# Mixing 128-column with 64-column weight tiles in layer 1's plain blocks of an eight-core decoder trunk

### What does this kernel compute?

```python
for l in range(DEPTH):                                   # DEPTH 2, D_MODEL 1024, SEQ 512, FFN 2816
    mod = (c_act @ ada_w[l] + ada_b[l])[:, None, :]
    sh1, sc1, g1, sh2, sc2, g2 = jnp.split(mod, 6, axis=-1)
    h = rms_norm(x, norm1_w[l]) * (1 + sc1) + sh1
    proj = h @ w_in[l]
    q, k, v, z, gates = jnp.split(proj, [Q_END, K_END, V_END, Z_END], axis=-1)
    ...
    y_attn = sliding_window_attention(q, k, v, attn_sinks[l])
    y_sgu = spatial_gating(gelu(z), sgu_ln_w[l], sgu_ln_b[l], sgu_w[l], sgu_b[l])
    gate_a, gate_b = jnp.split(jax.nn.sigmoid(gates), 2, axis=-1)
    merged = gate_a * (y_sgu @ proj_a[l]) + gate_b * (y_attn @ proj_b[l])
    x = x + g1 * (merged @ w_out[l])
    h2 = rms_norm(x, norm2_w[l]) * (1 + sc2) + sh2
    x = x + g2 * conv_ffn(h2, w_gate[l], w_up[l], conv_w[l], conv_b[l], w_down[l])
return rms_norm(x, final_norm_w)
```

### What was edited?

The stationary width was 64 columns for every k-tile of layer 1's plain users. After the change it depends on the k-tile: the last three of eight k-tiles (in G only the last one) use two 128-column weight tiles instead of four 64-column ones. Layer 0 keeps 128 columns throughout. The values that are multiplied and the PSUM banks are the same.

```diff
+WIDE = ((DT, DT), (3, 1))
 HI_AHEAD, LO_AHEAD = 3, 2
...
             def plain(u, src, c0, n, ready, before):
 
-                width = HD if u.l else P
                 total = sum(blocks[b][3] for b in u.blocks)
...
                     for k in range(kt):
                         ready(done + k)
+                        width = P if k >= kt - WIDE[u.l][u.kind == "G"] else HD
                         for c in range(0, BC, width):
                             j, p0 = divmod(c, P)
                             ins = mm(PS[p0:p0 + width, 2 * u.slot + j, 0:n], WS[w_slot[b]][:, k, c:c + width],
```

### What does the profiler show before the change?

How to read it: one execution, slowest core, us unless ns; L and a number is a source line. 1 busy time by engine, 2 the same in 40 slices (tenths; PEclk the granted TensorE clock), 3 DMA queues, 4 the chain that set the end, 5 groups by cost and what they waited for, 6 DMA issues and landing times.

```text
span 679.2 us, 14604 instructions; the slowest of 8 cores (668.6 to 679.2 us)
## 1 busy us (share of the span) xinstructions
PE 584.7 (86%) x6220; PEld 555.0 (82%) x6220; DVE 412.3 (61%) x907; ACT 229.4 (34%) x481; POOL 15.5 (2%) x30
## 2 busy tenths in 40 slices
PE   0319999999999999699999899969979775799996
PEld 0119999989889999699999899959867675798895
DVE  1788746788778545978988699886445201422212
ACT  1437121134322001486676363463313200232211
POOL 0000001021000000000000000000001000000000
PEclk9959999999999999899999989979989989688887
DMA  8998999997899999467777999999699999799920
GB/s 210 340 347 286 342 291 343 329 291 248 255 324 341 346 321 336 180 217 255 249 266 241 264 344 342 323 347 350 233 315 345 338 341 323 265 317 337 353 111 16
DMA packets 36096, 197.38 MB, mean 291 GB/s; under 512 B 5056, under 2 KB 5440, under 8 KB 19520
## 3 DMA queue, kind: packets, MB, share of 16 engines
q1 hardware_dynamic: 35600, 195.89, 86.0%
q10 hardware_dynamic: 432, 0.56, 0.5%
HBM read 196.18 MB, written 0.26 MB: 289 GB/s over the span
## 4 chain that ended last, share of the span: by engine, by line
PE 80%; issue 5%; DMA 5%; DVE 4%; SPq 4%; ACT 1%; ACTq 0%; DVEq 0%
PE PS L665 35%; PE PS L645 14%; PE PS L683 7%; PE PS L646 6%; SPq L520 3%; DMA WS<-weights 3%; PE PS L749 3%; PE PS L750 3%; PE PS L751 3%; PE PS L591 3%; DMA ADA<-ada 2%; PE PS L618 2%; PE PS L762 2%; PE PS L602 1%; DVE WL L992 1%
## 5 line engine op out<-in xcount | busy, mean ns | idle before, releaser
L665 PE MATMUL PS<-HF,WS 128*64 128x66 f32 (+1 forms) x2240 | 155.3, 259 | 12.8 <-issue 10.4
L665 PEld LDWEIGHTS PS<-HF,WS 128*64 128x64 f32 (+1 forms) x2240 | 146.7, 160 | 23.8 <-issue 21.4
L1004 DVE CUSTOM_DVE_ANT_0 ADA<-ADA,COND 128x1024 f32<-128x1024 f32 x80 | 95.7, 1220 | 27.2 <-DMA ADA<-ada 26.9
L645 PE MATMUL PS<-H,WH 128*128 128x392 f32 x352 | 105.2, 370 | 4.4 <-DVE H L1068 4.4
L992 DVE TENSOR_TENSOR WL<-WS,WH 128x2048 fp32r<-128x2048 f32 (+1 forms) x44 | 98.1, 2236 | 3.2 <-ACT WH L807 3.1
L807 ACT ACTIVATE WH<-WS 128x2048 fp32r<-128x2048 f32 (+1 forms) x44 | 82.0, 1872 | 44.5 <-DMA WS<-weights 44.5
L646 PE MATMUL PS<-H,WL 128*128 128x196 f32 x352 | 90.1, 256 | 0.0
L645 PEld LDWEIGHTS PS<-H,WH 128*128 128x128 f32 x352 | 67.7, 192 | 4.6 <-issue 4.6
L646 PEld LDWEIGHTS PS<-H,WL 128*128 128x128 f32 x352 | 68.9, 196 | 0.0
L645 PE MATMUL PS<-FF,WH 128*128 128x388 f32 x176 | 52.7, 370 | 4.1 <-issue 3.4
L900 ACT ACTIVATE SM<-SM,NMX 128x257 f32<-128x257 f32 (+2 forms) x48 | 22.4, 468 | 91.1 <-DVE NMX L1274 91.1
(11 more groups left out here) (131 smaller groups left out, 816.2 us busy)
## 6 DMA issues: line engine op xcount, KB each, us to landing
WS<-weights SPq DMA_DIRECT2D x126, 1024.0 KB, 12.0
ADA<-ada SPq DMA_DIRECT2D x96, 512.0 KB, 13.2
WS<-weights SPq DMA_DIRECT2D x8, 768.0 KB, 14.0
LN<-ln SPq DMA_DIRECT2D x2, 1024.0 KB, 16.7
X<-x SPq DMA_DIRECT2D x1, 1296.0 KB, 16.7
MIXW<-mixw SPq DMA_DIRECT2D x2, 512.0 KB, 14.8
MIXB<-mixb SPq DMA_DIRECT2D x1, 784.0 KB, 13.7
CST<-consts SPq DMA_DIRECT2D x1, 768.0 KB, 28.0
```

The source lines that it names most:

```text
L645: mm(dst, WH[:, w, k, wc], x2, start=done + k == 0, stop=False)
L665: ins = mm(PS[p0:p0 + width, 2 * u.slot + j, 0:n], WS[w_slot[b]][:, k, c:c + width], src[:, done + k, c0:c0 + n], start=done + k == 0, sto ...
L1004: v.tensor_tensor_reduce(tile, tile, COND[:], 1.0, 0.0, ALU.mult, ALU.add, accum_out=ADA_SUM[:, n:n + 1]).then_inc(ada_sum, 1)
```

### How long did it take before?

| | before |
|---|---|
| time, median of 2 runs | 678.93 us (678.71 to 679.14) |
| the profiled execution's own time | 681.02 us |
| its span, slowest core (core 4) | 679.2 us |
| spans of all cores | 668.6 to 679.2 us |
| TensorE busy | 584.7 us (86%) |
| mean granted TensorE clock, core 4 / all cores | 0.935 / 0.930 to 0.957 |
| DMA of weights | blocks of 1024.0 KB, 12.0 us from issue to landing |
| HBM read | 196.18 MB, 289 GB/s over the span |
| share of the chain that ended last: line 665 | 35% |

### What was expected?

It took layer 1's first half to be bound by the weight stream. Path delays of +0.9 us, less 0.4 us for a better-kept clock, gave likeliest 679.4 us, 8 in 10 between 675.0 and 681.8.

### What happened to the run time?

Run time went down by 1.7%.

The changed kernel takes 668.13 us (median of 11 runs, 667.14 to 671.71), the kernel before 680.99 us (median of 10 runs beside them). The ratio is 0.983, with a 95% interval of 0.9804 to 0.9855: faster by 1.7%, where the prediction had a small loss and a range whose lower end was 675.0 us.

What follows compares the result with a forecast made beforehand.

Steps and rivals of the forecast that it cites:

- The prediction's first step: Layer 1's first half: bound by the stream of weights, a block of 1024 KB taking 3.2 us at 326 GB/s.
- a wait for data: Layer 1's first half: TensorE does four U blocks in 7.75 us, then waits 2.32 us for data.
- 105 ns for an instruction with 128 stationary and 66 moving columns: Wide k-tiles of layer 1: 4 instructions of 105 ns, 0.42 us a k-tile, 0.18 us more than narrow.
- 0.54 us more for a block: Layer 1: work added to each of 28 blocks; with 0.18 us for each of 11 G blocks, 17 us in all.
- the added time went into the pauses: Layer 1's first half: a block takes 2.5 us, under 3.2, so most added work falls into TensorE's waits for data.
- delay the norm, the stream and the feed-forward part by 0.72 us: From O3 through the norm: O3 ends 0.54 us later, G0 adds 0.18 us, shifting the stream and what follows.
- 0.18 us for the last G: After TensorE's last wait, 0.45 us, among the G users: only G10's wide tile counts, adding 0.18 us.
- where the prediction saw added work: G and UP pairs: later G users add to their 0.82 us for 24 instructions, but TensorE still waits until its last wait.
- The strongest way to the other side: G, UP and D: added work lifts the slowest core's clock from 0.81 towards 1.0, ending about 674 us; no separate chance given.

### Why was the prediction wrong?

**What set the time.** In layer 1's first half TensorE did not wait for weights but for its own instructions. The prediction's first step, that this half is bound by the weight stream at 3.2 us a block, is the one that failed. The share of the DMA was 1.0 and TensorE had waits, and from both it concluded a wait for data. But every block there from the first of Q on had landed at least 21 us ahead of its use, and the queue of loads itself waited 118.1 us for TensorE to free slots. TensorE paused every 126 or 127 recorded matmuls, and each pause ended 1.2 to 1.6 us behind a packet of 16384 bytes of instructions, which came 6.8 us apart. With 64-column tiles a block has 128 instructions of matmuls (64 weight loads, 64 matmuls), so that two blocks used up a packet in 4.0 us and TensorE then stood until the next came.

**What the change did.** Three wide k-tiles cut the block to 104 instructions and stretch its work to 2.80 us. In the first half of layer 1 (from the end of the last block ahead of U to the end of O3) TensorE's busy time rose on the median core from 79.2 to 93.0 us, and its pauses fell from 21.2 us to none: the half went from 100.9 to 93.6 us, and the whole kernel from 680.99 to 668.13 us. The main cause is the number of instructions that TensorE has to fetch. With 448 instructions added to the kernel before that do nothing, all else as it was, it took 695.19 against 681.79 us, paused every 113 matmuls instead of every 127, and its pauses in the half grew from 21.2 to 30.1 us. With two wide k-tiles in eight instead of three, 112 instructions a block, 6.1 us of pauses were left on the median core. With all tiles narrow, and so many matmuls left out that a block had as few instructions as after the change, the kernel took 665.62 us where the kernel before took 679.33 us beside it: neither a wide tile nor a higher clock is needed for such a gain, though this run also has less work (11.5 us less busy time and 3.7 us less waiting in the half). What the change keeps is the difference of the two terms above, 21.2 us of pauses less 13.8 us of work.

**Why packets are late.** Most loads of weights cut to an eighth from the last block of GB on, the instructions unchanged, gave 616 narrow matmuls in one run without a pause, and 643.27 us against 681.79 us. The stream of weights does bind TensorE, but by holding up its instructions, not its data. Whether a packet stands behind weights in a DMA engine's queue or shares the memory with them was not separated.

**The price of a wide tile.** The prediction took 105 ns for an instruction with 128 stationary and 66 moving columns, from the spatial mix (half of whose instructions have 66 rows only), and so 0.54 us more for a block. In a row of wide matmuls 112 ns were measured, close to that. But a block took 2.80 us instead of 1.87, 0.93 us more: 3 x 0.21 us for the three wide k-tiles, and 0.30 us where the width changes from narrow to wide and back, a term that the prediction did not have. The missing term makes the kernel slower and did not decide: the added time went into the pauses, as the prediction had it for another reason.

**The terms on the path.** The prediction let the last O block delay the norm, the stream and the feed-forward part by 0.72 us, and added 0.18 us for the last G. Instead, the half up to the last O block was 7.3 us shorter on the median core. The G and UP pairs, where the prediction saw added work, gained too, 61.7 to 59.5 us, with pauses down from 7.2 to 2.1 us on the median core: with G narrow again and all else changed the kernel took 671.08 us, its pairs 62.8 us against 59.5, and TensorE's waits there were 8.7 us against 3.2 (slowest cores, 590 to 650 us).

**The clock.** The strongest way to the other side, that the slowest core regains its clock in G, UP and D, did happen beside this. On the two slowest cores D runs without a pause, so that its time there shows the clock alone. Before (core 4), then after (core 2), chain of waits; start, us, what:

```profile
653.85 5.94 PE PS L683 x88
```

```profile
645.20 4.95 PE PS L684 x88
```

The same 88 matmuls took 5.94 us at a granted clock of 0.81 and 4.95 us at 1.00. Over D this is 24.9 against 20.9 us, 4 us of the 11.5 us between the spans of the two slowest cores, but two of eight cores only were so slow before. The other six ran D at 1.00 in both kernels; three of them lost a pause of 0.6 to 1.1 us at its start. Nor does the low clock make up the gain: of 14 executions of the kernel before that ran beside the experiments, eight had no core with a mean clock below 0.94, and they took 676.5 to 682.3 us. In the first half the clock rose from 0.915 to 1.000 on the median core as the pauses went, but in the narrow kernel with matmuls left out it stayed at 0.921 and the half took 86.6 us. And a high clock is not enough: the changed kernel with 672 idle instructions in the way of its wide matmuls had clocks of 0.964 to 0.971 and took 695.64 us. What brought the low clock in D about stays open: cores at that level in D were seen in the kernel before and in the narrow kernel with fewer matmuls, both with about 20 us of pauses, but not in the kernel before with 448 idle instructions added, which had the most (30.1 us).

### What carries over to other kernels?

When TensorE waits and the profile names no releaser, count the matmuls between two waits before taking it for data: a constant count (here 127, one packet of 256 instructions) means that the instructions are late, and that holds though the DMA is fully busy with other things. Then time per instruction counts, not time per column: fewer and larger matmuls win even where each is dearer, up to the point at which TensorE's own time meets the packets' pace (here three of eight k-tiles; two left 6.2 us of pauses). Count the places where the width changes as well: two in a block cost 0.30 us here. Wide k-tiles last in one block and first in the next would halve their number; no run here tried that. A slot freed late by TensorE and a load landed long before its use are read from the loads' own waits and their times to landing.

### What did the runs show of the hardware?

- TensorE's instructions came in packets of 16384 bytes on a DMA queue of their own. In the first half of layer 1, where the DMA moved 309 to 356 GB/s (windows of 10 us, 535 to 575 us, core 4), they were 6.8 us apart, though each lasted about 1 us. This is no fixed pace: in the narrow kernel with matmuls left out they were 7.3 us apart, with pauses too. With the stream cut they came as fast as they were used, 4.7 us apart on the median core.
- With 66 moving columns a float32 matmul (as the profile counts them) took 29 to 31 ns at 64 stationary columns and 112 ns at 128, in a row: twice the columns in almost four times the time. Going from 64 to 128 columns and back cost 0.30 us more for a block (1.87, 2.59 and 2.80 us with none, two and three wide k-tiles).
- Waits on a semaphore reached long ago are not free on TensorE: two of them compile to one instruction; ahead of a wide matmul each such instruction cost 39 ns (93.6 to 119.6 us for 672), among narrow ones 17 ns of TensorE's busy time (79.2 to 86.9 us for 448).
